# A trunk layer on eight cores: the second group's convolution wholly on VectorE, LayerNorm's last tile later, a wide closing norm

## The chip, the cores and the metric

The kernel runs on all 8 cores of one Trainium2 chip, each core on its own prompt sequence. The metric is the device time in microseconds of the slowest core. Before the change it is 1175.68 us, the median of 3 runs.

## What is computed

One layer of a decoder trunk: a SwiGLU block, a mixing block of two head groups, a second SwiGLU block, a closing RMSNorm.

```python
x = x + 0.5 * swiglu(rmsnorm(x, g1), w1g, w1u, w1d)
h = rmsnorm(x, gm)
z = h @ w_in + b_in
u = z[..., :C_CONV] * jax.nn.sigmoid(z[..., C_CONV:2 * C_CONV])
c = depthwise_causal_conv(u_ext, w_dw, b_dw)          # 31 taps, 512 channels
c = jax.nn.silu(layernorm(c, ln_g, ln_b))
q = multiscale_pool(p_ext, pos0, w_pool, pool_scale)
x = x + jnp.concatenate([c, q], axis=-1) @ w_out + b_out
x = x + 0.5 * swiglu(rmsnorm(x, g2), w2g, w2u, w2d)
y = rmsnorm(x, norm_final)
```

The width is 1024, the hidden width 2816. A core has 2064 prompt positions and 64 sample positions.

## The kernel before

**Tiling.** Channels lie on the partitions, positions on the free axis. The positions of a core are cut into two groups: group 0 has 1024 columns in two tiles of 512, group 1 has 1104 columns (1040 of the prompt and 64 of the samples) in three tiles of 368. The stream x goes in chunks of 128 channels by one tile; a tile has 8 chunks. Chunks are named by the phase that makes them, with group, tile and channel block: ("d1", G, t, d) behind the first SwiGLU, ("out", G, t, d) behind the mixing block, ("d2", G, t, d) behind the second SwiGLU. Between phases they lie in DRAM (`xr`) and in a pool of slots in on-chip memory.

**Order.** Every engine has its own program, written out by hand, and the engines meet at semaphores. TensorE runs: gate/up of group 0, its down phase, the projection z of group 0, gate/up and down of group 1, z of group 1, the diagonal products `conv(1)`, `out_phase(0)`, then second SwiGLU's gate/up of group 0, its down phase, `out_phase(1)`, gate/up and down of group 1. A unit is one output chunk in a PSUM bank. In the down and out phases there are two banks (`psd`), so unit n waits until VectorE has taken unit n-2 out of its bank (the function `residual`, signal `v_x`).

**The convolution.** For every position it is a sum of 31 products of a channel's weight with the shifted tile `ubuf`. Four channel blocks c = 0 to 3, of 1040 columns each in group 1. VectorE does one tap as one instruction over 1040 columns, in `conv(count)`, which takes the next `count` of the list `conv_order`. The running sum of group 1 lies in `c32`, which shares its memory with the input of z, so that it is free only when z is done. The first KH taps ("early" ones) of c = 0 and 1 therefore go to `head`, other memory, while z still runs. For c = 2 and 3, TensorE does the first 4 taps (PEK) as products with a diagonal matrix behind z, and ScalarE copies them out of PSUM; VectorE goes on from tap 4. All taps must be done by chunk 8 of the down phase of ("d2", 0), where LayerNorm's statistics of group 1 start.

**LayerNorm.** For each tile: ScalarE copies and squares, TensorE sums, VectorE makes the variance (`ln_var`), ScalarE takes the root, VectorE multiplies (`ln_prod`, `ln_scale`) and subtracts (`ln_shift`), the latter two over all four channel blocks in one instruction, and ScalarE applies silu (`ln_out`). `beside_second(n)` sets behind which chunk of the down phase each of these stands. `out_phase(1)` begins on VectorE with `ln_shift(1, 2)`, on ScalarE with `ln_out(1, 2)`. The input of the last gate/up phase (`copy_chunk`) shares its memory with the sums in `c32` too, and waits for `ln_out(1, 2)`.

**Closing norm.** At the end ScalarE makes the factor `rr` of the last tile (`root`), VectorE multiplies each of the 8 chunks by it and by the gain (`normalise`, one instruction a chunk), and ScalarE's and SyncE's queues store four chunks each.

**Names in the rows.** L1128 and L1121 are convolution taps, L1071 the residual of an out phase, L1082 that of a down phase, L1094 the adding of squares, L1063 `normalise`, L1210, L1215, L1221 and L1227 LayerNorm's var, prod, scale and shift, L635 the diagonal products, L655 the out units, L562 and L567 gate/up and z, L586 the norm's sums, L833 and L835 `root`, L886 `ln_out`, L524 a store of y.

## Time and profile before

| | us |
|---|---|
| median of 3 runs, slowest core | 1175.68 |
| the profiled execution, its own time | 1175.56 |
| its span, core 5, first to last instruction | 1174.0 |
| spans of the 8 cores | 1170.5 to 1174.0 |
| TensorE busy / VectorE busy | 1137.5 / 775.4 |
| ScalarE busy / GpSimd busy | 363.0 / 82.9 |

The profile is of one execution on its slowest core. The span is the time between its first and last instruction; 1.56 us of the execution's own time lie around it. PE is TensorE, DVE is VectorE, ACT is ScalarE, POOL is GpSimd, SP is SyncE. A busy share is a mean over stages, so the rows further down show single places.

### The profile page before, as it was taken

How to read it: one execution, taken by the hardware profiler on the slowest of the kernel's cores; microseconds unless marked ns; L12 is line 12 of the kernel's file. 1: busy time of each engine (PE TensorE's matmuls, PEld its weight loads, DVE VectorE, ACT ScalarE, POOL GpSimd, SP SyncE). 2: the span in 40 equal slices, each digit the busy share in tenths (PEclk: the TensorE clock that was granted, in tenths of full speed). 3: DMA queues.
4: the chain of work that ended last, by engine and by line, in shares of the span. 5: the costliest groups of instructions: out<-in, count | busy, mean ns of one | idle time of the engine just before them, and what ended most of it. 6: DMA issues, size and time to landing. Idle time of an engine off the chain costs nothing.

```text
span 1174.0 us, 19354 instructions; the slowest of 8 cores (1170.5 to 1174.0 us)
## 1 busy us (share of the span) xinstructions
PE 1137.5 (97%) x6289; PEld 614.8 (52%) x6289; DVE 775.4 (66%) x1120; ACT 363.0 (31%) x629; POOL 82.9 (7%) x159
## 2 busy tenths in 40 slices
PE   6999999999999999999999999999989999999996
PEld 3444444444566666666653444444445666666663
DVE  3445555655999999655676989998366544443345
ACT  3323431143213111153644123111476422211121
POOL 1100000010000000001000000000000100000000
PEclk8999999999999999999998999999999999999998
DMA  8999764597444444139896944445328998444022
GB/s 202 172 192 181 156 140 135 108 200 151 74 71 73 72 73 72 60 100 180 139 250 162 214 82 75 78 74 90 54 89 259 189 212 184 73 72 73 1 72 103
DMA packets 63695, 145.42 MB, mean 124 GB/s; under 512 B 7760, under 2 KB 31312, under 8 KB 63568
## 3 DMA queue, kind: packets, MB, share of 16 engines
q0 software_dynamic: 22448, 80.91, 41.6%
q1 hardware_dynamic: 24304, 37.85, 12.0%
q10 hardware_dynamic: 16848, 25.44, 6.0%
q8 instruction: 54, 0.88, 0.3%
q14 instruction: 41, 0.34, 0.1%
HBM read 198.64 MB, written 27.65 MB: 193 GB/s over the span
## 4 chain that ended last, share of the span: by engine, by line
PE 90%; DVE 3%; DMA 3%; ACT 2%; issue 2%; SPq 0%; ACTq 0%; DVEq 0%
PE psu L567 29%; PE psg L562 28%; PE psd L616 27%; PE psd L655 4%; DMA sb_xc<-xh 2%; DVE sb_xa L1063 1%; PE pss L586 1%; DMA y<-sb_xc 1%; DMA sb_xc<-xr 0%; ACT sb_xa L886 0%; ACT L833 0%; PE psg L676 0%; PE psd L665 0%; PE psu L677 0%; DVE sb_xc L1063 0%
## 5 line engine op out<-in xcount | busy, mean ns | idle before, releaser
L616 PE MATMUL psd<-sb_h,sb_w 128*128 128x368 bf16 (+1 forms) x1760 | 319.7, 343 | 0.0
L616 PEld LDWEIGHTS psd<-sb_h,sb_w 128*128 128x128 bf16 x1760 | 172.2, 98 | 144.2
L1029 DVE TENSOR_TENSOR sb_h<-psu,sb_sg 128x368 bf16<-128x368 f32 (+1 forms) x220 | 131.9, 600 | 121.9 <-ACT sb_sg L771 68.5
L567 PE MATMUL psu<-sb_xb,sb_w 128*128 128x368 bf16 x1200 | 211.5, 319 | 0.4 <-ACT sb_sg L790 0.4
L562 PE MATMUL psg<-sb_xb,sb_w 128*128 128x368 bf16 x1200 | 211.5, 319 | 0.3 <-ACT sb_sg L788 0.3
L562 PE MATMUL psg<-sb_xa,sb_w 128*128 128x512 bf16 x800 | 192.9, 382 | 12.2 <-DMA sb_w<-wgu 5.2
L567 PE MATMUL psu<-sb_xa,sb_w 128*128 128x512 bf16 x800 | 191.6, 383 | 2.4 <-DVE sb_h L1029 2.3
L562 PEld LDWEIGHTS psg<-sb_xb,sb_w 128*128 128x128 bf16 x1200 | 117.3, 98 | 70.9 <-issue 0.9
L567 PEld LDWEIGHTS psu<-sb_xb,sb_w 128*128 128x128 bf16 x1200 | 117.3, 98 | 70.2 <-issue 0.7
L562 PEld LDWEIGHTS psg<-sb_xa,sb_w 128*128 128x128 bf16 x800 | 78.6, 98 | 110.3 <-issue 20.3
L567 PEld LDWEIGHTS psu<-sb_xa,sb_w 128*128 128x128 bf16 x800 | 78.5, 98 | 98.3 <-issue 6.2
L1128 DVE SCALAR_TENSOR_TENSOR sb_xa<-sb_u,sb_consts,sb_xa 128x1024 f32<-128x1024 bf16 x104 | 129.3, 1279 | 0.0
L771 ACT ACTIVATE sb_sg<-sb_sg 128x368 f32<-128x368 f32 (+1 forms) x110 | 61.3, 558 | 211.2 <-DVE sb_sg L1041 211.1
L779 ACT ACTIVATE sb_sg<-psg 128x368 f32<-128x368 f32 (+1 forms) x110 | 57.7, 526 | 212.0 <-PE psg L562 185.5
L1128 DVE SCALAR_TENSOR_TENSOR sb_xb<-sb_u,sb_consts,sb_xb 128x1040 f32<-128x1040 bf16 x96 | 120.0, 1298 | 0.0
L1041 DVE TENSOR_TENSOR sb_sg<-psg,sb_u 128x368 f32<-128x368 f32 (+1 forms) x110 | 66.0, 600 | 58.9 <-PE psg L562 53.4
L813 ACT ACTIVATE sb_sq<-sb_xc 128x368 bf16<-128x368 f32 (+1 forms) x90 | 49.4, 553 | 148.5 <-DVE sb_xc L1080 76.5
L1433 POOL DMA_DIRECT2D sb_w<-wgu x88 | 47.0, 539 | 603.6 <-PE psu L567 381.9
L1078 DVE SCALAR_TENSOR_TENSOR sb_sg<-psd,sb_u 128x368 f32<-128x368 f32 (+1 forms) x40 | 24.1, 602 | 67.7 <-PE psd L616 67.7
L1082 DVE SCALAR_TENSOR_TENSOR sb_xc<-psd,sb_xc 128x368 f32<-128x368 f32 (+1 forms) x40 | 24.1, 602 | 63.4 <-PE psd L616 63.4
L813 ACT ACTIVATE sb_acc<-sb_xc 128x512 bf16<-128x512 f32 (+1 forms) x41 | 23.5, 572 | 81.8 <-DVE sb_xc L1082 45.9
L1433 POOL DMA_DIRECT2D sb_w<-wd x44 | 23.3, 529 | 294.6 <-PE psu L567 287.8
(140 smaller groups left out, 688.0 us busy)
## 6 DMA issues: line engine op xcount, KB each, us to landing
sb_w<-wgu POOLq DMA_DIRECT2D x88, 512.0 KB, 10.9
sb_w<-wd POOLq DMA_DIRECT2D x44, 512.0 KB, 5.6
sb_xc<-x SPq DMA_DIRECT2D x48, 184.0 KB, 14.9
sb_xc<-xr SPq DMA_DIRECT2D x30, 256.0 KB, 14.9
xr<-sb_xc ACTq DMA_DIRECT2D x28, 256.0 KB, 2.6
sb_w<-win POOLq DMA_DIRECT2D x12, 512.0 KB, 9.3
xr<-sb_xc ACTq DMA_DIRECT2D x32, 184.0 KB, 3.6
sb_xc<-xr SPq DMA_DIRECT2D x23, 184.0 KB, 21.7
```

The lines of the kernel that those rows point to most:

```text
L562: ins = e.matmul(psg[pair][:, 0:N], lhsT=gu_w(n, 0, kc), rhs=xT[G][:, kc, c0:c0 + N], start=(kc == 0), stop=(kc == KC - 1))
L567: ins = e.matmul(psu[pair][:, 0:N], lhsT=gu_w(n, 1, kc), rhs=xT[G][:, kc, c0:c0 + N], start=(kc == 0), stop=(kc == KC - 1))
L616: ins = e.matmul(psd[DNO[x] % 2][:, 0:N], lhsT=flat_w(n0, flat), rhs=h[:, j, c0:c0 + N], start=(j == 0), stop=(j == JC - 1))
L655: ins = e.matmul(psd[DNO[x] % 2][:, 0:N], lhsT=w, rhs=src, start=(k == 0), stop=(k == KC - 1))
L771: e.activation(out=dst[:, 0:N], in_=dst[:, 0:N], func=AF.Silu).then_inc(a_g.s, 1)
L779: e.activation(out=dst[:, 0:N], in_=psg[UNIT_NO[u] % 2][:, 0:N], func=AF.Silu).then_inc(a_g.s, 1)
L813: e.activation(out=square_of(ch), in_=xs(ch), func=AF.Square).then_inc(a_sq.s, 1)
L1029: e.tensor_tensor(out=h[:, j, c0:c0 + N], in0=psu[UNIT_NO[u] % 2][:, 0:N], in1=sg_t[k][:, 0:N], op=ALU.mult).then_inc(v_un.s, 1)
L1041: e.tensor_tensor(out=sg_t[k % NSG][:, 0:N], in0=psg[UNIT_NO[u] % 2][:, 0:N], in1=rru[:, c0:c0 + N], op=ALU.mult).then_inc(v_gs.s, 1)
L1078: e.scalar_tensor_tensor(out=part, in0=psd[DNO[x] % 2][:, 0:N], scalar=0.5, in1=rru[:, c0:c0 + N], op0=ALU.mult, op1=ALU.mult).then_inc(v_ ...
L1128: ins = e.scalar_tensor_tensor(out=acc, in0=ubuf[:, c, k:k + Np], scalar=cc(C_WDW + c * CONV_W + k), in1=was, op0=ALU.mult, op1=ALU.add)
L1433: e.dma_start(out=ring[n % NW][:, :], in_=w_src(n), max_dma_last_dim=8192).then_inc(d_w[n % NW].s, 16)
```

## The change

The change has five parts.

- The diagonal products are gone (PEK is zero): 24 matmuls, their weights' load and six ScalarE copies. VectorE does the 8 taps instead. Early taps of group 1 are 12 a channel block, where they were 8, and `out_phase(0)` has 2 taps among its units, where it had 4. Two more taps stand at chunk 7 of the down phase of ("d2", 0).
- LayerNorm's last tile: `ln_prod` and `ln_scale` move from chunk 15 of the down phase to behind the first residual of `out_phase(1)`, `ln_shift` behind the second, and `ln_out(1, 2)` on ScalarE behind the squares of the first two chunks.
- The copies of chunks ("out", 1) for the last gate/up by VectorE stand four chunks later (CLAG); ScalarE's first one stands behind `ln_out(1, 2)`.
- In every down phase the squares' adding lags by one chunk instead of two for the last two chunks; the last down phase had that for its last three.
- The closing norm: ScalarE multiplies each chunk of the last tile by its gain in place behind its square, and VectorE then multiplies four chunks at a time by `rr`, in two instructions. The slots of the last tile are made contiguous for it, one chunk of the tile before moves to a gate buffer, and each half is one store, the first from ScalarE's queue, the second from SyncE's.

```diff
-PEK = ((0, 0, 0, 0), (0, 0, 4, 4))
-KH = 8
+PEK = ((0, 0, 0, 0), (0, 0, 0, 0))
+KH = (8, 12)
 LAG = 2
+CLAG = 4
...
+            room = (range(NX, NX + NXE), (*range(KC, NX), NX + NXE + 1), range(KC))
+            slot[ch] = room[ch[2]][ch[3]]
...
+        def store_quad(e, i):
+
+            c, n = TILES[1][2]
+            c += COL0[1] - NMETA
+            e.wait_ge(v_y.s, v_y.at(i))
+            e.dma_start(out=y[4 * i:4 * i + 4, :, c:c + n].rearrange("d p n -> p d n"), in_=quad(i)).then_inc(d_y[i].s, 16)
...
-            conv(1)
             out_phase(0)
...
+                if ch[:3] == ("d2", 1, 2):
+                    e.wait_ge(a_sq.s, a_sq.at(ch))
+                    e.activation(out=xs(ch), in_=xs(ch), func=AF.Identity, scale=cc(C_GF + ch[3])).then_inc(a_gf.s, 1)
+                if ch[0] in ("d1", "out"):
+                    store(e, ch)
...
+                    if (G, n) == (1, 1):
+                        ln_out(1, 2)
+                        for i in (0, 1):
+                            copy_late(("out", 1, 0, i))
...
-            for d in range(1, KC, 2):
-                store_y(e, ("d2", 1, 2, d))
+            store_quad(e, 0)
...
-                elif n == 15:
-                    ln_prod(1, 2)
-                    ln_scale(1, 2)
...
-                    lag = 1 if (kind, G) == ("d2", 1) and n >= len(seq) - 3 else LAG
+                    lag = 1 if n >= len(seq) - 2 else LAG
...
-                if G == 1:
-                    ln_shift(1, 2)
...
+                    if G == 1 and n == 0:
+                        ln_prod(1, 2)
+                        ln_scale(1, 2)
+                    if G == 1 and n == 1:
+                        ln_shift(1, 2)
+                    if G == 1 and n >= CLAG and seq[n - CLAG] in v_xn.value:
+                        copy_chunk(seq[n - CLAG])
...
-                    if G == 0 and n in ((1, 5, 9, 13) if KH == 8 else (1, 5)):
+                    if G == 0 and n in (1, 5):
                         conv(1)
...
-            conv(2 * KH - 6)
+            conv(2 * KH[1] - 6)
             e.wait_ge(pe_u.s, pe_u.at(z_units(1)[-1]))
             sample_new(0)
             out_phase(0)
...
-            for d in range(KC):
-                normalise(("d2", 1, 2, d))
+            e.wait_ge(a_rs.s, a_rs.at(("d2", 1, 2)))
+            for i in range(2):
+                e.wait_ge(a_gf.s, a_gf.at(4 * i + 3))
+                e.tensor_tensor(out=quad(i), in0=quad(i), in1=rr[:, 0:TILES[1][2][1]].unsqueeze(1).broadcast_to([128, 4, TILES[1][2][1]]), op=ALU.mult).then_inc(v_y.s, 1)
```

The first place is VectorE's program at the end of z of group 1 and the start of `out_phase(0)`. `sb_h<-sb_u,sb_consts,sb_h` are early taps, `sb_usext` and the row `128x64` are the sample convolution, `sb_sg<-psd` the first two residuals. Before:

```order
L1160 SCALAR_TENSOR_TENSOR sb_usext<-sb_usnew,sb_consts,sb_usext 128x16x3 x4
L1128 SCALAR_TENSOR_TENSOR sb_h<-sb_u,sb_consts,sb_h 128x1040 x10
L1162 SCALAR_TENSOR_TENSOR sb_xb<-sb_usnew,sb_consts,sb_usext 128x64 x4
L1071 SCALAR_TENSOR_TENSOR sb_sg<-psd,sb_consts,sb_sg 128x512 x2
L1128 SCALAR_TENSOR_TENSOR sb_xb<-sb_u,sb_consts,sb_h 128x1040
```

In the changed kernel, at the same place:

```order
L1184 SCALAR_TENSOR_TENSOR sb_usext<-sb_usnew,sb_consts,sb_usext 128x16x3 x4
L1152 SCALAR_TENSOR_TENSOR sb_h<-sb_u,sb_consts,sb_h 128x1040 x18
L1186 SCALAR_TENSOR_TENSOR sb_xb<-sb_usnew,sb_consts,sb_usext 128x64 x4
L1095 SCALAR_TENSOR_TENSOR sb_sg<-psd,sb_consts,sb_sg 128x512 x2
L1152 SCALAR_TENSOR_TENSOR sb_xb<-sb_u,sb_consts,sb_h 128x1040
```

Eight more taps stand in front of the first residual.

The second place is VectorE's program at the end of the down phase of ("d2", 0) and the start of `out_phase(1)`. The last `sb_xc<-psd,sb_xc` is chunk 15's residual, `sb_usext<-psd` the first residuals of the out phase, `128x4x368` scale and shift. Before:

```order
L1210 SCALAR_TENSOR_TENSOR sb_sg<-psu,sb_sg 128x368
L1082 SCALAR_TENSOR_TENSOR sb_xc<-psd,sb_xc 128x512
L1094 TENSOR_TENSOR sb_acc<-sb_acc,sb_sq 128x512
L1215 TENSOR_TENSOR sb_sg<-psg,sb_sg 128x368
L1221 TENSOR_TENSOR sb_xb<-sb_xb,sb_sg 128x4x368
L1094 TENSOR_TENSOR sb_acc<-sb_acc,sb_sq 128x512
L1227 TENSOR_TENSOR sb_xb<-sb_xb,sb_sg 128x4x368
L1071 SCALAR_TENSOR_TENSOR sb_usext<-psd,sb_consts,sb_usext 128x368 x2
```

In the changed kernel:

```order
L1234 SCALAR_TENSOR_TENSOR sb_sg<-psu,sb_sg 128x368
L1106 SCALAR_TENSOR_TENSOR sb_xc<-psd,sb_xc 128x512
L1118 TENSOR_TENSOR sb_acc<-sb_acc,sb_sq 128x512
L1095 SCALAR_TENSOR_TENSOR sb_usext<-psd,sb_consts,sb_usext 128x368
L1239 TENSOR_TENSOR sb_sg<-psg,sb_sg 128x368
L1245 TENSOR_TENSOR sb_xb<-sb_xb,sb_sg 128x4x368
L1095 SCALAR_TENSOR_TENSOR sb_usext<-psd,sb_consts,sb_usext 128x368
L1251 TENSOR_TENSOR sb_xb<-sb_xb,sb_sg 128x4x368
L1087 SCALAR_TENSOR_TENSOR sb_xc<-sb_xc,sb_consts,sb_rr 128x512
```

The first residual stands ahead of prod and scale, the second ahead of shift; the third comes behind shift and one `normalise`.

The third place is the end of ScalarE's program, from the last chunk's square on. Before:

```order
L813 ACTIVATE sb_acc<-sb_usext 128x368
L524 DMA y<-sb_xc 128x368 x4
L833 ACTIVATE sb_rr<-pss,sb_epsc 128x368
L835 ACTIVATE sb_rr<-sb_rr 128x368
L524 DMA y<-sb_xc 128x368 x3
```

In the changed kernel:

```order
L828 ACTIVATE sb_acc<-sb_xc 128x368
L834 ACTIVATE sb_xc<-sb_xc,sb_consts 128x368
L529 DMA y<-sb_xc 128x368 x3
L529 DMA y<-sb_sg 128x368
L857 ACTIVATE sb_rr<-pss,sb_epsc 128x368
L859 ACTIVATE sb_rr<-sb_rr 128x368
L540 DMA y<-sb_xc 128x4x368
```

The gain's multiplication stands between the square and the four stores of the tile before, and the closing stores are one here and one on SyncE's queue.

## Rows read from the trace of the kernel before

**Rows 1.** The page: its first line, and each engine's busy time and share.

```profile
span 1174.0 us, 19354 instructions; the slowest of 8 cores (1170.5 to 1174.0 us)
...
PE 1137.5 (97%) x6289; PEld 614.8 (52%) x6289; DVE 775.4 (66%) x1120; ACT 363.0 (31%) x629; POOL 82.9 (7%) x159
```

**Rows 2.** Timeline of TensorE: start, duration in us, instruction, count, [idle before <-releaser].

```profile
596.88 1.42 PE L635 MATMUL psd<-sb_u,sb_w 128*128 128x368 bf16 x8
598.48 2.90 PE L635 MATMUL psd<-sb_u,sb_w 128*128 128x304 bf16 x16 [0.18 <-ACT sb_xb L849]
601.62 1.02 PE L655 MATMUL psd<-sb_xa,sb_w 128*128 128x512 bf16 x4 [0.23 <-ACT sb_xb L849]
...
605.07 1.03 PE L655 MATMUL psd<-sb_xa,sb_w 128*128 128x512 bf16 x4
```

**Rows 3.** Timeline of VectorE, end of z and out phase 0.

```profile
586.71 12.21 DVE L1128 SCALAR_TENSOR_TENSOR sb_h<-sb_u,sb_consts,sb_h 128x1040 f32<-128x1040 bf16 x10
598.83 0.87 DVE L1162 SCALAR_TENSOR_TENSOR sb_xb<-sb_usnew,sb_consts,sb_usext 128x64 f32<-128x64 f32 x4
603.61 0.75 DVE L1071 SCALAR_TENSOR_TENSOR sb_sg<-psd,sb_consts,sb_sg 128x512 f32<-128x512 f32 x1 [3.91 <-PE psd L655]
...
628.13 1.30 DVE L1128 SCALAR_TENSOR_TENSOR sb_xb<-sb_u,sb_consts,sb_xb 128x1040 f32<-128x1040 bf16 x1
```

**Rows 4.** Timeline of TensorE, first gate/up unit behind out phase 0.

```profile
632.22 0.38 PE L562 MATMUL psg<-sb_xa,sb_w 128*128 128x512 bf16 x1 [0.88 <-DVE sb_xa L1063]
...
634.54 1.25 PE L562 MATMUL psg<-sb_xa,sb_w 128*128 128x512 bf16 x2 [1.28 <-DVE sb_xa L1063]
636.20 0.59 PE L562 MATMUL psg<-sb_xa,sb_w 128*128 128x512 bf16 x1 [0.41 <-DVE sb_xa L1063]
```

**Rows 5.** Stretches: engines' busy us, then PEclk (granted clock), DMA share, GB/s.

```profile
880.40:883.50 3.10, 3.10 (x11) 1.43 (x10) 2.04 (x4) 2.48 (x6) 0.00 (x0) 0.50 0.26 95
634.60:641.20 6.60, 6.11 (x14) 1.98 (x15) 2.15 (x4) 1.89 (x3) 0.00 (x0) 0.50 1.00 183
1168.00:1172.40 4.40, 0.00 (x0) 0.00 (x0) 2.98 (x6) 0.00 (x0) 0.00 (x0) 0.50 0.92 340
```

**Rows 6.** Timeline of VectorE, chunk 15 of the down phase and out phase 1.

```profile
873.42 0.69 DVE L1082 SCALAR_TENSOR_TENSOR sb_xc<-psd,sb_xc 128x512 f32<-128x512 f32 x1 [2.22 <-PE psd L616]
...
875.00 1.69 DVE L1221 TENSOR_TENSOR sb_xb<-sb_xb,sb_sg 128x1472 f32<-128x1472 f32 x1
...
876.94 1.68 DVE L1227 TENSOR_TENSOR sb_xb<-sb_xb,sb_sg 128x1472 f32<-128x1472 f32 x1
878.54 1.10 DVE L1071 SCALAR_TENSOR_TENSOR sb_usext<-psd,sb_consts,sb_usext 128x368 f32<-128x368 f32 x2
```

**Rows 7.** Timeline of TensorE, third and fifth unit of out phase 1.

```profile
879.29 0.78 PE L655 MATMUL psd<-sb_h,sb_xa 128*128 128x368 bf16 x4 [3.48 <-DVE sb_usext L1071]
...
883.89 0.79 PE L655 MATMUL psd<-sb_h,sb_xa 128*128 128x368 bf16 x4
```

**Rows 8.** The chain that ended last: start, duration in us, what.

```profile
891.18 6.16 DMA y<-sb_xc
897.47 4.90 DMA sb_xc<-xr
```

**Rows 9.** Timeline of TensorE behind the first down phase.

```profile
256.97 0.59 PE L586 MATMUL pss<-sb_acc,sb_ones_ln 128*128 128x512 bf16 x2 [1.69 <-DVE sb_acc L1094]
```

**Rows 10.** Timelines of ScalarE and VectorE at the end of the program.

```profile
1163.52 1.84 ACTq L524 DMA_DIRECT2D y<-sb_xc  x4
1165.52 0.57 ACT L833 ACTIVATE sb_rr<-pss,sb_epsc 128x368 f32<-128x368 f32 x1 [1.56 <-DVE sb_xc L1063]
...
1166.79 3.68 DVE L1063 SCALAR_TENSOR_TENSOR sb_xc<-sb_xc,sb_consts,sb_rr 128x368 f32<-128x368 f32 x7 [2.20 <-ACT sb_rr L835]
...
1171.06 0.34 ACTq L524 DMA_DIRECT2D y<-sb_usext  x1
```

**Rows 11.** The stores of y in the last 24 us: time from issue to landing.

```profile
DMA to landing us min/median/max: 1.9/2.0/2.4
```

More of the change, by code:

```diff
@@ L434, in build_program @@
                     xn_order = [ch for ch in xn_order if ch[:2] != ("out", 1)]
-                    for n, ch in enumerate(chunks("out", 1)):
-                        xn_order += [ch] if ch not in BY_ACT else []
+                    seq = chunks("out", 1)
+                    for n in range(len(seq) + CLAG):
+                        xn_order += [seq[n - CLAG]] if n >= CLAG and seq[n - CLAG] not in BY_ACT else []
                         xn_order += [late.pop(0)] if 1 <= n < 7 else []
@@ L440, in build_program @@
                 xn_order += [("d2", 0, 0, d) for d in range(2)]
+        a_gf = sig("a_gf", range(KC))
+        v_y = sig("v_y", range(2))
+        d_y = [sig(f"d_y{i}", range(1), 16) for i in range(2)]
         v_const = sig("v_const", range(4))
@@ L1113, in conv @@
                     Np = NP[G]
[L1114 removed]
+                    early = c < 2 and k < KH[G]
                     acc = head[c][:, 0:Np] if early else c32[G][:, c, 0:Np]
[L1116 to L1117 removed]
+                    was = head[c][:, 0:Np] if c < 2 and k <= KH[G] else acc
+                    if (c < 2 and k == KH[G]) or (c >= 2 and k == 0):
                         e.wait_ge(pe_u.s, pe_u.at(z_units(G)[-1]))
@@ L1317, in out_phase @@
                     normalise(("out", 0, 0, KC - 1))
+                else:
+                    for ch in seq[-CLAG:]:
+                        if ch in v_xn.value:
+                            copy_chunk(ch)
             e.memset(epsc[:, :], EPS).then_inc(v_const.s, 1)
```

40 lines of the change are left out of this document (17 added, 23 removed).

## The prediction, made before the changed kernel was run

> **What bounds the kernel now.** I read the page's busy times first: TensorE works 1137.5 of 1174.0 us [rows 1]. So 36.5 us at most are to be had from waits; a change that takes work from TensorE gains that work only where nothing else then ends last. Then I read the timelines of TensorE and VectorE side by side at the places the change touches. The reader should see four. Behind z of group 1, TensorE does diagonal products from 596.88 to 601.62 and then out units at 1.73 us each, 605.07 less 601.62 halved [rows 2]; VectorE meanwhile runs ten early taps, finishes at 599.7 and then idles 3.91 us until the first unit is there [rows 3]. That idle time is the cover under which the change puts taps. At the end of the same out phase TensorE waits for VectorE's normalised chunks, 0.88, 1.28 and 0.41 us in the rows shown [rows 4], and the granted clock is 0.50, that is 1.2 GHz, for 6.6 us around it [rows 5]. At out phase 1 it waits 3.48 us for a residual that stands behind LayerNorm's last scale and shift [rows 6, 7], and the clock is again at 0.50 for 3.1 us right behind [rows 5]. At the end come VectorE's eight closing multiplications and the stores [rows 10].
>
> **Part 1: the diagonal products and the 18 taps.** Gone from TensorE: 596.88 to 601.62, 4.7 us [rows 2]. The first two out units then run from 596.88 to 596.88 + 2 x 1.73 = 600.3. The third needs the first residual. On VectorE the run of early taps starts at 586.71 as before and has 18 taps at (598.83 - 586.71)/10 = 1.21 us: to 608.5. The sample rows take 0.87 [rows 3], to 609.4, and the residual 0.7, to 610.1. The third unit starts at about 610.2, where it started at 605.07 [rows 2]. So the 4.7 us taken away are more than given back: TensorE stands for 9.9 us, and the phase is 5.1 us later. The idle 3.9 us of before were no cover: with the diagonal products gone the first unit is done 4.7 us sooner, so ten taps would just fit and each further one is a wait. The start of the third unit would break even with about four taps fewer. The loads of x, the output weights and the second residual are not late: the residual of chunk 1 follows within 0.7 us, when its unit is long done. **+5.1 us.**
>
> A wait of 9.9 us also costs the clock. After 3.48 us of waiting the rows show 1.2 GHz for 3.1 us of full work, after the broken waits of [rows 4] for 6.6 us [rows 5]. Half of a stretch of dense work at 1.2 GHz is lost: 1.6 to 3.3 us. A wait nearly three times as long will surely lower the clock, and the out units behind it are dense (VectorE needs about 1 us for each, TensorE 1.73), so I take the middle, **+2.4 us**; bounds 1.6 and 3.3.
>
> The two taps that leave the out phase stood behind its tenth and fourteenth chunk. The later one, from 628.13 [rows 3], stood in front of seven of the eight normalisations on which TensorE waits [rows 4], with VectorE busy from it to the last of them. These come 1.2 us earlier: **-1.2 us**. If the shorter wait also keeps the clock at 2.4 GHz, half of 636.2 to 641.2 comes on top, 2.5 us. Most of the wait remains, so I count 0.3 of it, together **-1.5**; bounds -1.2 and -3.7. The two taps more in the down phase of ("d2", 0) stand where VectorE waits for TensorE and cost nothing; without that cover they would be 2.4 us.
>
> **Part 2: LayerNorm's last tile.** Chunk 15's residual ends at 874.0 [rows 6]. With the adding of squares VectorE is there at 874.4, when the first out unit is just done, and the first residual ends at 875.2. The third unit was ready for its bank at 879.29 - 3.48 = 875.8 [rows 7] and now starts there. But the work is only moved. Prod (0.5) and scale (1.6) run to 877.4, the second residual to 878.0: the fourth unit waits for it, about 1.2 us, and by my estimate 0.3 us more for a sum that needs ScalarE's square of chunk 15, which stands behind LayerNorm's silu of tile 1. Then shift 1.6, one normalisation 0.7 and the third residual 0.5: 880.8. The fifth unit starts at 880.9 where it started at 883.89: 3.0 us earlier. The stores of y behind the normalisations, and the loads into their slots, follow. This chain, 6.16 and then 4.90 us of DMA [rows 8], sets units 13 to 16, and its first link is ScalarE's issue behind the square of chunk 7, also 2.9 us earlier. ScalarE's silu of the last tile ends about 0.9 us later than before (shift ends at 879.6, not 878.6), with the squares of two chunks done ahead of it, so it holds nothing. Against this: two waits of 1.5 and 0.9 us in four may lower the clock as the one of 3.48 did, and cost half of 3.1 again. I take **-2.7**; bounds -1.2 (clock falls, loads don't follow wholly) and -3.2. The copies four chunks later end about 0.3 us behind where they did, ahead of a first gate/up unit that isn't waited for: nothing.
>
> **Part 3: the lag.** In the first down phase the sum's last addition now stands ahead of two normalisations, and TensorE's wait of 1.69 us [rows 9] shrinks by 1.1. But the next thing late is unchanged: ScalarE's two table loads, the root, and eight normalisations for z, which start from chunk 15's square. That chain moves by about 0.15 us. **-0.2**; bounds 0 and -0.35. The other down phases show no such wait.
>
> **Part 4: the closing norm.** ScalarE's program gets a wait for its own square and a multiplication ahead of the four stores of the tile before. Their issue took 1.84 us from 1163.52, and the root's first step came at 1165.52, right behind [rows 10]; I add 0.5, the time of such an instruction on 368 columns (0.57 in [rows 10]). So `rr` and VectorE's start move from 1166.79 to 1167.3. A multiplication over 4 x 368 columns has a row, scale with 1.69 us [rows 6]; two take 3.3 and end at 1170.6, where eight narrow ones ended at 1171.0. Instructions are saved, time hardly. The stores lose: the first data are ready at 1169.0, not 1167.4, and the last store carries 754 kB, not 188. At the 340 GB/s of the closing stretch [rows 5] it needs 2.2 us instead of 0.55, less the 0.4 won: +1.3. By the whole amount, 1.51 MB at 340 GB/s is 4.4 us behind a start 1.6 us later: +1.6. **+1.4**; bounds -0.4 (it lands in 1.9 us as the small ones do [rows 11]) and +2.0. The Trainium skill, "DMA: Bandwidth & Descriptors", section "Anatomy of one DMA", has a fixed part of about 2.0 us and bytes over 436 GB/s for a transfer issued by GpSimd. By it 188 kB would take 2.4 us and 754 kB 3.7, so the end would come 0.9 us later and the sum be +4.0, not +4.5; the trace's 1.9 to 2.4 us for the small stores agree roughly, and a large one no row shows.
>
> **The sum.** 5.1 + 2.4 - 1.5 - 2.7 - 0.2 + 1.4 = +4.5 us. Against the profiled execution's own 1175.56 (span 1174.0, 1.56 around it; 0.12 below the median of 1175.68) that gives 1180.1. All bounds at their low ends give -0.9, 1174.6; at their high ends +8.0, 1183.6.
>
> **The rivals.**
> - *The waits cancel.* The clock is back after 1.6 us lost, the fall at 634.6 disappears (-3.7), LayerNorm gives 3.0 and the stores cost 0.5: +0.3, 1175.9. For it: the clock's stretches differ by a factor of two in [rows 5]. Against: several things must go well. Chance 0.15.
> - *The wait isn't there and the change does what it removes.* -4.7 - 1.5 - 2.7 - 0.2 + 1.4 = -7.7, 1167.9. It would need taps under 0.8 us; ten equal ones took 1.21. Chance 0.03.
> - *Out phase 1 gains nothing.* The wait is split in two, the clock falls there, and the DMA chain stays: +1.5 there, 3.3 for the clock behind the taps, stores +2.0: 5.1 + 3.3 - 1.2 + 1.5 + 2.0 = +10.7, 1186. Chance 0.08.
> - *Slower by over 2%: the clock stays at 1.2 GHz through out phase 0.* Fourteen units at 3.46 instead of 1.73 us are +24.2 instead of 2.4: 1201.9. It decides if each unit has a wait of its own behind the long one. VectorE's 1 us a unit speaks against it. Chance 0.02.
>
> **The numbers.** The forecast, a slowdown of 1 to 8 us, has 0.72. The range 1174.6 to 1184.0 holds it and the first rival, and leaves out the other three and a little more. About 2% is what a measurement of this kernel can tell from no change. No case but the last reaches it; for what none of them has I keep 0.01 on either side: faster by over that 0.01, within 0.96, slower 0.02 + 0.01 = 0.03.
>
> **What would show it.** In the changed profile: one wait of 9 to 10 us on TensorE's third out unit of phase 0 with VectorE's first residual as releaser; granted clock 0.50 there and for 3 to 7 us behind; 0.4 to 0.6 us less wait before the first gate/up unit behind it, ended 1.2 us sooner; in out phase 1 two waits of 1 to 2 us instead of 3.48; two multiplications of 1.69 us at the end with the last instruction 3.5 to 4.5 us behind the second. It is wrong if the first wait is under 5 us, or if the clock stays at 2.4 GHz there.

## The result and the profile after

The changed kernel takes 1180.97 us, the median of 6 runs (1179.02 to 1182.2), beside 1175.68 for the kernel before, measured with it. The ratio is 1.0036, 95% interval [1.0022, 1.0049]: slower by about 4 us, and less than 2%. The forecast was 1180.1 us, within 1174.6 to 1184.0. Every time from here on is a median of fast runs: in some runs the cores of one die show a lower granted clock and take longer, and the expectations still count these in, as in the 1170.3 us of the kernel with ten taps, which is 1169.63 here.

| | before | after |
|---|---|---|
| profiled execution, its own time, us | 1175.56 | 1180.89 |
| its span, slowest core, us | 1174.0 (core 5) | 1179.0 (core 4) |
| TensorE busy, us | 1137.5 | 1133.9 |
| VectorE busy, us | 775.4 | 782.5 |

The page's first line and busy times, which answer [rows 1]:

```profile
span 1179.0 us, 19304 instructions; the slowest of 8 cores (1172.2 to 1179.0 us)
...
PE 1133.9 (96%) x6265; PEld 613.7 (52%) x6265; DVE 782.5 (66%) x1122; ACT 365.0 (31%) x631; POOL 82.0 (7%) x158
```

TensorE has 24 matmuls and 3.6 us less to do, and its span is 5.0 us longer. So its idle time grew by 8.6 us. TensorE's timeline on core 4, the place of [rows 2], shows where:

```profile
597.70 1.03 PE L671 MATMUL psd<-sb_xa,sb_w 128*128 128x512 bf16 x4
598.56 1.03 PE L671 MATMUL psd<-sb_q,sb_w 128*128 128x512 bf16 x4
609.40 1.87 PE L671 MATMUL psd<-sb_xa,sb_w 128*128 128x512 bf16 x4 [9.81 <-DVE sb_sg L1095]
611.06 1.91 PE L671 MATMUL psd<-sb_q,sb_w 128*128 128x512 bf16 x4
612.76 1.91 PE L671 MATMUL psd<-sb_xa,sb_w 128*128 128x512 bf16 x4
614.47 1.29 PE L671 MATMUL psd<-sb_q,sb_w 128*128 128x512 bf16 x4
615.59 1.03 PE L671 MATMUL psd<-sb_xa,sb_w 128*128 128x512 bf16 x4
```

The third out unit waits 9.81 us, and the same four matmuls then take 1.87 to 1.91 us instead of 1.03. VectorE's timeline names what it waits for, beside [rows 3]:

```profile
585.79 21.91 DVE L1152 SCALAR_TENSOR_TENSOR sb_h<-sb_u,sb_consts,sb_h 128x1040 f32<-128x1040 bf16 x18
607.62 0.86 DVE L1186 SCALAR_TENSOR_TENSOR sb_xb<-sb_usnew,sb_consts,sb_usext 128x64 f32<-128x64 f32 x4
608.40 1.40 DVE L1095 SCALAR_TENSOR_TENSOR sb_sg<-psd,sb_consts,sb_sg 128x512 f32<-128x512 f32 x2
```

Eighteen taps of 1.22 us stand without a gap ahead of the first residual. The stretches of the changed kernel, in the columns of [rows 5]:

```profile
609.40:614.50 5.10, 5.10 (x13) 1.80 (x14) 2.37 (x3) 1.68 (x3) 0.00 (x0) 0.50 0.44 154
614.80:620.00 5.20, 5.20 (x25) 2.39 (x24) 2.30 (x4) 1.26 (x2) 0.00 (x0) 0.98 0.38 149
642.30:645.50 3.20, 3.20 (x9) 1.16 (x8) 0.00 (x0) 1.88 (x2) 0.00 (x0) 0.50 1.02 188
883.50:886.50 3.00, 1.95 (x12) 1.11 (x13) 3.00 (x4) 2.28 (x6) 0.00 (x0) 1.00 0.17 63
1174.00:1178.00 4.00, 0.00 (x0) 0.00 (x0) 0.57 (x1) 0.00 (x0) 0.00 (x0) 0.50 1.00 374
```

Behind the long wait the granted clock is 0.50, that is 1.2 GHz, for 5.1 us and then back at 2.4. It falls once more behind the waits at 640. In out phase 1 (the row from 883.50) it is now at 2.4, where [rows 5] has 1.2.

**One table for all kernels.** Which core is the slowest of an execution is partly chance: the first unit of z alone starts between 259 and 264 us on the eight cores of one run. So from here on I cut each core's span at fixed units in TensorE's timeline and take the median over the eight cores:

- A: from the end of z of group 1 to the first gate/up unit behind out phase 0 (diagonal products included)
- B: from there to the second SwiGLU's first down unit of group 0
- C: from the first unit of out phase 1 to the first gate/up unit behind it
- D: from the last statistics matmul to the end

All stretches between these differ by under 0.1 us from kernel to kernel, apart from the one up to z of group 1, in which the lag is changed. Its effect shows from the first gate/up unit behind the first down phase to the first unit of z of group 0: 9.82 us before, 9.80 in e1_taps_only, and 9.28 in all eleven kernels that have the new lag, within 0.25 on every core.

| kernel | A | B | C | D | ratio to before, interval |
|---|---|---|---|---|---|
| before | 33.65 | 160.80 | 41.46 | 10.49 | |
| after | 40.67 | 159.43 | 38.73 | 11.42 | 1.0036 [1.0022, 1.0049] |
| e1_taps_only | 40.91 | 159.49 | 41.32 | 10.50 | 1.0055 [1.0042, 1.0067] |
| e2_ten_early | 29.45 | 159.75 | 37.54 | 11.39 | 0.9941 [0.9928, 0.9953] |
| e3_fourteen | 36.29 | 159.61 | 37.59 | 11.42 | 1.0004 [0.9994, 1.0014] |
| e4_filler | 38.90 | 159.48 | 39.62 | 11.51 | 1.0029 [1.0018, 1.0040] |
| e5_narrow_close | 29.45 | 159.50 | 39.08 | 10.68 | 0.9935 [0.9921, 0.9948] |
| e6_root_first | 29.44 | 159.57 | 38.35 | 10.71 | 0.9940 [0.9925, 0.9954] |
| e7_ln_back | 29.45 | 159.54 | 40.28 | 11.23 | 0.9951 [0.9938, 0.9963] |
| e8_late_taps | 29.19 | 160.52 | 38.07 | 11.45 | 0.9944 [0.9932, 0.9957] |
| e9_early_root | 29.44 | 157.03 | 39.52 | 10.75 | 0.9904 [0.9891, 0.9918] |
| e10_wide_root | 29.44 | 159.56 | 37.96 | 9.97 | 0.9918 [0.9905, 0.9930] |
| e11_both | 29.44 | 156.01 | 38.25 | 9.96 | 0.9903 [0.9888, 0.9918] |

After less before is +7.02, -1.37, -2.73 and +0.93, and -0.54 for the lag: +3.3 us. The medians of the runs differ by 5.3, the ratio says 4.2 (2.6 to 5.8). The stretches are those of the median core, the time is that of the slowest.

C is the noisy one: it holds loads of 5 to 6 us in a chain, and in one run (e2_ten_early) it is 36.4 us on one core and 41.0 on another. A, B and D are repeated by unchanged code within 0.3.

### The profile page after: what moved, and what is told of

It reads as the page before. It is cut to its first block, busy times and chain, and to the rows that moved or that the text cites. A ratio compares the mean times of both kernels' runs of the same rounds, so it can differ in the third digit from the quotient of the medians.

```text
span 1179.0 us, 19304 instructions; the slowest of 8 cores (1172.2 to 1179.0 us)
## 1 busy us (share of the span) xinstructions
PE 1133.9 (96%) x6265; PEld 613.7 (52%) x6265; DVE 782.5 (66%) x1122; ACT 365.0 (31%) x631; POOL 82.0 (7%) x158
## 4 chain that ended last, share of the span: by engine, by line
PE 88%; issue 3%; DMA 3%; DVE 3%; ACT 2%; DVEq 0%; ACTq 0%; SPq 0%
PE psu L583 29%; PE psg L578 28%; PE psd L632 27%; PE psd L671 3%; DMA sb_xc<-xh 2%; DVE sb_xa L1087 1%; PE pss L602 1%; DMA sb_xc<-xr 1%; DMA y<-sb_xc 0%; PE psu L693 0%; PE psd L681 0%; PE psg L692 0%; DVE sb_h L1152 0%; ACT sb_xa L910 0%; DVEq L291 0%
## 5 line engine op out<-in xcount | busy, mean ns | idle before, releaser
L1152 DVE SCALAR_TENSOR_TENSOR sb_h<-sb_u,sb_consts,sb_h 128x1040 f32<-128x1040 bf16 (+1 forms) x36 | 44.1, 1287 | 0.0
```

The costliest lines, as they stand in the source:

```text
L1152: ins = e.scalar_tensor_tensor(out=acc, in0=ubuf[:, c, k:k + Np], scalar=cc(C_WDW + c * CONV_W + k), in1=was, op0=ALU.mult, op1=ALU.add)
```

## The experiments

The number of taps in VectorE's run ahead of the first residual is 10 in the kernel before and 18 after. "Ten" and "fourteen" below are counts of that run, in the code 8 and 10 early taps a channel block; where an expectation says "ten early taps per chunk", the run of ten is meant.

### e1_taps_only: the first part alone

```diff
-PEK = ((0, 0, 0, 0), (0, 0, 4, 4))
-KH = 8
+PEK = ((0, 0, 0, 0), (0, 0, 0, 0))
+KH = (8, 12)
...
-            conv(1)
             out_phase(0)
...
-                    if G == 0 and n in ((1, 5, 9, 13) if KH == 8 else (1, 5)):
+                    if G == 0 and n in (1, 5):
                         conv(1)
```

This is the kernel before with the diagonal products gone and the taps as in the change; LayerNorm, the lag and the closing norm are those of before.

> The kernel before with the first part of the change alone: no diagonal products, 12 early taps a channel block, 2 taps in out phase 0. Theory (the 18-tap run holds the third out unit, and the clock falls in the wait): the time from the end of z to the first gate/up is 40.7 us as in the changed kernel, against 33.65 before; gate/up is 1.4 us shorter; the whole 5 to 6 us slower than before, about 1182. Rival (the loss lies in the closing norm and its large stores): this kernel is 4 to 5 us faster than before, as much as the diagonal products took.

Measured: 1183.19 us, ratio 1.0055, that is 6.5 us (4.9 to 7.9) slower. The prediction's terms for this part are 5.1 + 2.4 - 1.5 = +6.0. A and B moved as in the full change, +7.26 and -1.31, C and D did not move. So the slowdown is the first part's, and the rest of the change takes some of it back.

### e2_ten_early and e3_fourteen: shorter runs of taps

Both are the full change with fewer early taps. The taps taken out go into the out phase (two more, behind chunks 3 and 7, in the kernel with ten) and into the down phase of ("d2", 0).

```diff
-KH = (8, 12)
+KH = (8, 8)
...
-                if n < 8:
-                    conv(3 - n % 2 if n < 7 else len(pending["conv"]))
+                if n < 9:
+                    conv(3 if n < 8 else len(pending["conv"]))
...
-                    if G == 0 and n in (1, 5):
+                    if G == 0 and n in (1, 3, 5, 7):
```

> The changed kernel with 10 taps in the early run instead of 18 (KH 8), four taps in out phase 0 at chunks 1, 3, 5, 7, and the eight others in the down phase of (d2, 0): three behind each of the chunks 0 to 7, two behind chunk 8. Theory: no wait on the third out unit, end of z to gate/up 28.9 us (33.65 less 4.74); the down phase keeps its 81.0 us, since VectorE idles 11 us up to its chunk 8; the whole 1168 to 1170. Rival (eight taps more must be waited for somewhere, they only move): the wait appears in the down phase, which grows by 3 to 10 us, and the time stays at 1175 or more.

> The changed kernel with 14 taps in the early run (KH 10), two in out phase 0, the four others in the down phase of (d2, 0), three behind each of the chunks 0 to 7. Theory: the wait on the third out unit is 9.8 - 4 x 1.21 = 5.0 us; with the clock's 2 to 2.8 us the time from z to gate/up is 35.5 to 36.5 us; the whole about 1176. Rival (the wait isn't set by the taps' number): 9.8 us as in the changed kernel.

Measured: 1169.63 us (ratio 0.9941) with ten, 1177.03 (1.0004) with fourteen. Ten taps leave no wait at the third unit, on core 4 at 602.60:

```profile
600.60 1.03 PE L671 MATMUL psd<-sb_xa,sb_w 128*128 128x512 bf16 x4
601.46 1.03 PE L671 MATMUL psd<-sb_q,sb_w 128*128 128x512 bf16 x4
602.60 1.02 PE L671 MATMUL psd<-sb_xa,sb_w 128*128 128x512 bf16 x4
```

A is 29.45, 4.2 us under before, close to the 4.7 us of diagonal products taken away. The eight taps that now stand in the down phase cost nothing there, since no stretch but those of the table changed, so the rival is refuted. With fourteen, TensorE's timeline on core 4 has

```profile
596.59 1.03 PE L671 MATMUL psd<-sb_xa,sb_w 128*128 128x512 bf16 x4
...
605.17 1.86 PE L671 MATMUL psd<-sb_xa,sb_w 128*128 128x512 bf16 x4 [4.96 <-DVE sb_sg L1095]
606.83 1.91 PE L671 MATMUL psd<-sb_q,sb_w 128*128 128x512 bf16 x4
608.53 1.35 PE L671 MATMUL psd<-sb_xa,sb_w 128*128 128x512 bf16 x4
```

Its third unit starts 8.6 us behind z, against 605.07 - 596.88 = 8.2 in [rows 2]: the break-even of "about four taps fewer" holds for that unit. But A is 2.6 us longer than before, not 0.4, because the clock is lowered behind the 4.96 us of waiting. The clock's price is in the step from no wait to a wait: from ten taps to fourteen A grows by 6.84 us, of which 4.96 are the wait; from fourteen to eighteen by 4.38, where four taps are 4.9.

### e4_filler: the same wait, with TensorE kept busy

```diff
+                    if (G, n) == (0, 2):
+                        e.wait_ge(a_g.s, a_g.at(z_units(1)[-1]))
+                        e.wait_ge(a_b.s, a_b.at(z_units(1)[-1]))
+                        for _ in range(40):
+                            e.matmul(psu[1][:, 0:512], lhsT=ones_ln[:, :], rhs=wout_b[:, 0:512], start=True, stop=True)
                     out(G, t, d)
```

The full change, with 40 matmuls whose result is not used ahead of the third out unit.

> The changed kernel with 40 matmuls of 512 columns put on TensorE behind the second out unit, into a gate/up bank that is free, whose result nobody reads. They take 8.6 us at 2.4 GHz, inside the wait of 9.8. Theory (the wait lowers the clock and 2 to 2.8 us are lost behind it): the granted clock stays 1.0 from 597 to 625, z to gate/up falls from 40.7 to 38.2 us and the whole by 2 to 2.5 us. Rival (the clock costs nothing at this place, since VectorE sets the pace of the first units): no change from the changed kernel.

```profile
601.32 8.80 PE L727 MATMUL psu<-sb_xa,sb_ones_ln 128*128 128x512 bf16 x40
611.30 1.02 PE L671 MATMUL psd<-sb_xa,sb_w 128*128 128x512 bf16 x4 [1.19 <-DVE sb_sg L1100]
```

The matmuls fill 8.8 us of the wait, and the third unit's four take 1.02 us, not 1.87. The unit itself starts at the same place: 13.44 us behind the end of z here (597.86), 13.43 in the changed kernel (595.97), both on core 4. So only the clock differs. The granted clock over 595 to 625 us, in this kernel and in the changed one:

```profile
595.00:625.00 30.00, 28.81 (x140) 13.42 (x139) 25.45 (x32) 7.07 (x14) 0.53 (x1) 1.00 0.71 211
```

```profile
595.00:625.00 30.00, 20.19 (x84) 8.67 (x82) 22.71 (x29) 6.49 (x12) 0.53 (x1) 0.83 0.63 187
```

A is 38.90, so the wait alone costs 38.90 - 33.65 = 5.25 us and the clock 40.67 - 38.90 = 1.8 more. Core by core of the changed kernel the clock cost 1.4 to 2.7, and 2.7 on core 4, the slowest. The whole time, 1180.12, can't be told from the changed kernel's: the intervals overlap, and C was 0.9 us longer in this run. The reading rests on A alone.

### e5_narrow_close, e6_root_first, e10_wide_root: the closing norm

e5 is the kernel with ten taps and the closing norm of before. e6 and e10 have one edit more, e6 from e5 and e10 from the kernel with ten taps and the wide norm: the root stands ahead of ScalarE's stores of the tile before.

```diff
+                    if (f, G, t, d) == (1, 1, 2, KC - 1):
+                        root(("d2", 1, 2))
                     if (f, G) == (1, 1) and t and d >= 5:
...
-            root(("d2", 1, 2))
```

> The kernel with ten early taps per chunk (1170.3 us), with the closing norm of the kernel before: eight normalisations of one chunk each and eight stores of one chunk, instead of two products over four chunks and two stores. Theory: the wide closing norm costs time at the very end, 11.42 us from the last statistics matmul to the end against 10.49 with the narrow one, so this run ends 10.5 us after it and takes about 1169.4. Rival: the 0.9 us is chance between runs of different cores, the stretch stays at 11.4 and the time at 1170.3.

> As the run with ten early taps and the narrow closing norm, and the root of the last tile's statistics stands on ScalarE one unit earlier in the written order, ahead of the stores it still has to issue for the tile before. In the profile of the changed kernel those stores take ScalarE's queue for about 1.3 us (three issues from 1167.94) while the root waits. Theory: they lie on the closing chain, so the stretch from the last statistics matmul to the end falls by another 0.9 us, to 9.6, and the time to about 1168.5. Rival: the root isn't what ends the chain (the last transfers are, which share the queues' bandwidth with the delayed stores), and the time stays at 1169.4.

> The first kernel with ten taps in the run (1170.3 us, wide closing norm), with the root of the last tile one place earlier on ScalarE, ahead of the four stores of the tile before. With narrow stores this moved the root 0.8 us forward and the end not at all, since 384 GB/s of stores then ran for 4 us. Theory: in the wide norm the transfers wait for the multiplications (74 to 105 GB/s until the second of them is done), so there the root is on the chain and the stretch from the last statistics matmul to the end falls by 0.8 us, from 11.4 to 10.6. Rival: the displaced four stores run into the two wide ones, the bytes bind here too, and it stays at 11.4.

Measured for D: wide 11.39, narrow 10.68, narrow with the early root 10.71, wide with the early root 9.97. The times are 1169.63, 1169.33, 1170.64 and 1167.71 us. The first three can't be told apart by them; the last has a ratio of 0.9918 [0.9905, 0.9930] against 0.9941 [0.9928, 0.9953] for the first, and these intervals overlap only at their edge. So by D the wide norm costs 0.7 us with the root where it was, where the theory had 0.9; with narrow stores the root's place is worth nothing, so the rival holds there; and with wide ones it is worth 1.4 us. The 0.8 expected was the root's gain with narrow stores; with wide ones VectorE's first multiplication starts 1.44 us sooner.

ScalarE's and VectorE's timelines of the changed kernel show the queue, beside [rows 10]:

```profile
1167.26 0.51 ACT L828 ACTIVATE sb_acc<-sb_xc 128x368 bf16<-128x368 f32 x1 [2.22 <-DVE sb_xc L1104]
1167.87 0.60 ACT L834 ACTIVATE sb_xc<-sb_xc,sb_consts 128x368 f32<-128x368 f32 x1
1167.94 1.33 ACTq L529 DMA_DIRECT2D y<-sb_xc  x3
1169.36 0.42 ACTq L529 DMA_DIRECT2D y<-sb_sg  x1
1169.94 0.57 ACT L857 ACTIVATE sb_rr<-pss,sb_epsc 128x368 f32<-128x368 f32 x1 [1.47 <-issue]
```

```profile
1171.28 3.29 DVE L1448 TENSOR_TENSOR sb_xc<-sb_xc,sb_rr 128x1472 f32<-128x1472 f32 x2 [2.88 <-ACT sb_rr L859]
```

The root waits 1.47 us for nothing but ScalarE's own store issues. The stretches of the narrow kernel with the early root (core 5, from its last statistics matmul at 1156.36), and of the wide one (core 4, from 1155.99):

```profile
1159.36:1161.36 2.00, 0.00 (x0) 0.00 (x0) 2.00 (x5) 0.00 (x0) 0.00 (x0) 0.50 1.04 384
1161.36:1163.36 2.00, 0.00 (x0) 0.00 (x0) 1.44 (x3) 0.00 (x0) 0.00 (x0) 0.50 1.06 384
1163.36:1165.36 2.00, 0.00 (x0) 0.00 (x0) 0.00 (x0) 0.00 (x0) 0.00 (x0) 0.50 0.75 281
```

```profile
1158.99:1160.99 2.00, 0.00 (x0) 0.00 (x0) 2.00 (x2) 0.00 (x0) 0.00 (x0) 0.50 0.82 294
1160.99:1162.99 2.00, 0.00 (x0) 0.00 (x0) 0.60 (x1) 0.00 (x0) 0.00 (x0) 0.50 1.02 380
1162.99:1164.99 2.00, 0.00 (x0) 0.00 (x0) 0.00 (x0) 0.00 (x0) 0.00 (x0) 0.50 0.99 372
```

In the kernel with ten taps and the root behind the stores (core 4, last statistics matmul at 1155.36) the same place reads

```profile
1158.36:1160.36 2.00, 0.00 (x0) 0.00 (x0) 1.25 (x1) 0.51 (x1) 0.00 (x0) 0.60 0.19 60
1160.36:1162.36 2.00, 0.00 (x0) 0.00 (x0) 2.00 (x2) 0.00 (x0) 0.00 (x0) 0.50 0.28 105
```

With narrow stores the queues move 384 GB/s as soon as the multiplications run: bytes set when the last store lands. The early root of the wide norm lets its transfers begin while the displaced stores run, and closes the gap of 60 to 105 GB/s.

Why the wide norm with the early root then ends 0.7 us ahead of the narrow one, for the same bytes, shows once D is cut at the landing of the last store of y. The times are us behind the last statistics matmul, medians of the eight cores:

| kernel | first multiplication | last store lands | end | between the last two |
|---|---|---|---|---|
| before | 3.08 | 9.38 | 10.49 | 1.10 |
| after | 3.75 | 11.03 | 11.42 | 0.39 |
| e2_ten_early | 3.75 | 11.01 | 11.39 | 0.39 |
| e5_narrow_close | 3.08 | 9.32 | 10.68 | 1.33 |
| e6_root_first | 2.24 | 9.37 | 10.71 | 1.33 |
| e10_wide_root | 2.31 | 9.58 | 9.97 | 0.39 |

The wide stores land later in every pair. What they win comes behind the landing. SyncE's program ends with one wait for each signal of the list `(*d_st, *d_y, d_old, d_new)`. From the landing of the last store on, e6 (core 5) and e10 (core 4) have these waits (count, ns of one, first and last start):

```profile
L1544 SPq EVENT_SEMAPHORE  x22: 17/17/17, 1165.4 to 1166.5; - x22
L1547 SPq EVENT_SEMAPHORE  x3: 17/17/17, 1165.7 to 1165.8; - x3
```

The last narrow store is signalled in the middle of `d_st`, and 21 waits that are long fulfilled follow it, one each 0.05 us. The wide stores have signals of their own, `d_y`, near the end of the list. So the wide norm costs 1.7 us in the landing (11.01 against 9.32) and wins 0.9 in the waits behind it. By my estimate from these rows, narrow stores with the list in another order would end about 1 us sooner; no run has that.

### e7_ln_back: LayerNorm's last tile where it was

The kernel with ten taps, and `ln_prod(1, 2)`, `ln_scale(1, 2)`, `ln_shift(1, 2)`, `ln_out(1, 2)` and the copies (CLAG = 0) as before.

```diff
-CLAG = 4
+CLAG = 0
...
+                elif n == 15:
+                    ln_prod(1, 2)
+                    ln_scale(1, 2)
...
+                if G == 1:
+                    ln_shift(1, 2)
                 for n, ch in enumerate(seq):
...
-                    if G == 1 and n == 0:
-                        ln_prod(1, 2)
-                        ln_scale(1, 2)
-                    if G == 1 and n == 1:
-                        ln_shift(1, 2)
```

> The kernel with ten early taps per chunk (1170.3 us), with LayerNorm's last tile and the copies of out phase 1 where the kernel before has them, ahead of the phase. Theory: the later LayerNorm alone shortens out phase 1, which goes back from 37.5 to about 41.3 us on the median core, so the time is about 1173.5 (2.7 to 3.8 more). Rival: the phase is bound by the loads of the stored chunks (one of 6.30 us ends a wait of 3 us in it in both kernels), its length differs between runs by that alone, and the time stays within 1 us of 1170.3.

Measured: C is 40.28 against 37.54, +2.7, and the time 1171.02 against 1169.63, +1.4 with overlapping intervals. The 37.54 is the lowest C of the ten kernels with the new order, whose mean is 38.5, so these two numbers alone don't decide it. The start of the phase's fifth unit does, as it comes ahead of the loads that make C noisy. Counted from the phase's first unit it is 10.2 to 10.6 us on the eight cores of this kernel, 10.4 to 11.9 on those of the other two with the old order, and 7.80 or 7.81 on all 80 cores of the ten with the new one. The medians are 10.50 here and 10.74 before. So the order alone is worth 2.7 us at the fifth unit, and the rest of the phase is 29.7 to 31.8 us whatever the order. The theory holds for the stretch; the whole time, 1171.02, falls short of its 1173.5 and lies within the rival's 1 us. Over all kernels the means of C with the old and the new order are 2.6 us apart. TensorE's waits in the phase, in this kernel (core 2):

```profile
871.21 1.38 PE L671 MATMUL psd<-sb_h,sb_xa 128*128 128x368 bf16 x4 [3.34 <-DVE sb_usext L1093]
890.34 0.32 PE L602 MATMUL pss<-sb_acc,sb_ones_ln 128*128 128x368 bf16 x1 [2.21 <-DVE sb_acc L1116]
```

and in the changed kernel (core 4), at the place of [rows 7]:

```profile
878.38 0.79 PE L671 MATMUL psd<-sb_h,sb_xa 128*128 128x368 bf16 x4
...
883.68 0.38 PE L602 MATMUL pss<-sb_acc,sb_ones_ln 128*128 128x512 bf16 x1 [1.19 <-ACT sb_acc L828]
...
886.18 0.78 PE L671 MATMUL psd<-sb_h,sb_xa 128*128 128x368 bf16 x4 [0.87 <-DVE sb_psx L1095]
...
901.65 0.44 PE L602 MATMUL pss<-sb_acc,sb_ones_ln 128*128 128x368 bf16 x1 [3.15 <-DVE sb_acc L1118]
```

One wait of 3.34 us became two of 1.19 and 0.87. Behind the one wait the granted clock is 0.50 for 3.4 us or more on all 24 cores of the three kernels with the old order; behind the two it stays at 1.00 on all 80 of the others. The last wait of each kernel is for a stored chunk that comes back from DRAM: VectorE's residual at 900.64 in the changed kernel stands 3.93 us for the load. The chain of waits of the changed kernel has, at the place of [rows 8],

```profile
889.24 4.83 DMA y<-sb_xc
894.18 6.30 DMA sb_xc<-xr
```

These two transfers add up to 11.13 us where they were 11.06, so their length explains no difference. They end 22.1 us behind the phase's first unit, where those of [rows 8] ended 29.2 behind theirs (873.15 on that core), so they may be a different link of the chain.

### e8_late_taps: the taps of out phase 0 where they were

```diff
-                    if G == 0 and n in (1, 3, 5, 7):
+                    if G == 0 and n in (1, 5, 9, 13):
```

> The kernel with ten early taps per chunk (1170.3 us), with the taps that are done during out phase 0 at its chunks 1, 5, 9 and 13 as in the kernel before, instead of 1, 3, 5 and 7. Theory: a tap at the thirteenth chunk stands on VectorE ahead of the normalisations that the next stage's first matmuls wait for, and costs its own 1.2 to 1.4 us there: out phase 0 and the start of the stage behind it grow by 1.3 us, the time to about 1171.6. Rival: the gain of that stretch came from there being fewer taps at all, not from where they stand, and the time stays at 1170.3.

Measured: B is 160.52 against 159.75, +0.8; A is 0.26 shorter; the time is 1170.06 us against 1169.63, no different. TensorE's waits for the normalised chunks are 0.88, 0.29, 1.28, 0.29 and 0.41 us here (core 4), and 1.28, 0.29 and 0.62 with the taps earlier. That is 0.96 us more in sum. The kernel before has the first set on its core 4, with 0.62 at the end, so its late tap cost 3.36 less 2.19, 1.17 us of waiting, a tap's length. In B it is 0.8: the sign is the theory's, the size two thirds of it, and with the shorter A the net is +0.5, which the times can't show.

### e9_early_root and e11_both: what is left behind out phase 0

In e9, built on e5, ScalarE makes the root of the first tile behind chunk 1 of the second tile instead of 2, and the normalisations begin behind chunk 3 instead of 4.

```diff
-                    if t and d == (4 if G else 2):
+                    if t and d == (4 if G else 1):
...
-                    if G == 0 and t and d >= 4:
-                        for i in (0,) if d == 4 else (2 * d - 9, 2 * d - 8):
+                    if G == 0 and t and 3 <= d < 7:
+                        for i in (0,) if d == 3 else (2 * d - 7, 2 * d - 6):
```

> The kernel with ten taps in the run and the narrow closing norm (1169.3 us), and in out phase 0 ScalarE makes the root of the first tile one chunk earlier, and VectorE's eight normalisations of it stand one chunk earlier each (behind chunks 3 to 6 of the second tile instead of 4 to 7). In its profile TensorE waits 1.28, 0.29 and 0.62 us in the first gate/up unit behind the phase for the last three of them, and then runs at 1.2 GHz for one unit on six of eight cores (the stage is 159.5 us there and 158.08 on the others). Theory: these waits and the clock's fall are what is left of the place where the predicted gain for the late tap lay; without them the stage gu to dn is about 155.9 on all cores and the time 1165.7. Rival: a wait of about the same size comes up at the out units instead, since VectorE needs 2.3 us for each of the last four chunks and TensorE 1.73, and the time stays at 1169.3.

Measured: 1166.54 us, ratio 0.9904, and B is 157.03 or 157.04 on all eight cores, 2.5 us less on the median core. (The clock fell on seven of the eight cores of e5; the six of the expectation are those of the changed kernel.) The theory's 155.9 was not reached, since one wait remained, ended by the eighth normalisation, which stood behind the last residual and two additions. The clock did not fall behind it on any core:

```profile
624.48 1.67 PE L578 MATMUL psg<-sb_xa,sb_w 128*128 128x512 bf16 x7
627.90 0.38 PE L578 MATMUL psg<-sb_xa,sb_w 128*128 128x512 bf16 x1 [1.74 <-DVE sb_xa L1085]
628.11 1.89 PE L583 MATMUL psu<-sb_xa,sb_w 128*128 128x512 bf16 x8
```

e11 puts this edit on e10, with the eighth normalisation ahead of the last residual.

```diff
-                        for i in (0,) if d == 3 else (2 * d - 7, 2 * d - 6):
+                        for i in ((0,), (1, 2), (3, 4), (5, 6, 7))[d - 3]:
...
-                if G == 0:
-                    normalise(("out", 0, 0, KC - 1))
-                else:
+                if G == 1:
```

> The wide norm with the early root, the normalisations of out phase 0 one chunk earlier, and the eighth of them ahead of the last residual instead of behind it and two additions. With narrow stores the earlier seven left one wait of 1.74 us, ended by the eighth, which ran from 627.00 where it could run from 625.43. Theory: the parts add up: the wait falls to about 0.2 us, the stage gu to dn from 157.0 to about 155.5, the closing stretch is 10.0, and the time is 1166.6 less 0.75 less 1.5, about 1164.3. Rival: the last residual comes 0.7 us later and with it the second tile's last square and the statistics matmul behind the first gate/up unit, so the wait moves to that matmul and the stage stays at 157.0; the time is then 1165.8.

Measured: 1164.56 us, ratio 0.9903 [0.9888, 0.9918], 11 us under the kernel before and 16 under the changed one. By the ratio it is no faster than e9 (0.9904), each beside the kernel before as run with it, so its gain over e9 rests on the stretches: B is 156.01 on all cores and D 9.96. The wait is 0.16 us:

```profile
629.38 0.38 PE L578 MATMUL psg<-sb_xa,sb_w 128*128 128x512 bf16 x1 [0.16 <-DVE sb_xa L1088]
```

B fell by 1.0 where 1.5 was expected, though the wait fell by 1.58. Part of the rest shows at the second tile's chunks some 11 us on: three waits of 0.29 us stand there (core 0), where two of 0.28 and 0.29 stood. The second tile's chain is next in line, though at its chunks and not at the statistics matmul that the rival named. The time is 0.3 above the theory's and 1.2 below the rival's.

## Why the prediction held, term by term

The time came out inside the range. Three of its steps were off: the clock's price was taken to grow with the wait, the lag's gain lies outside its bounds, and the closing norm's term came near only with the help of something that it had left out.

| term | predicted | measured, from |
|---|---|---|
| third unit of out phase 0 later | +5.1 | +5.25, A of e4 less before |
| clock behind it | +2.4 (1.6 to 3.3) | +1.8 median core, 1.4 to 2.7 by core |
| a late tap less | -1.5 | -1.37, B; -0.8 by the edit alone, e8 |
| LayerNorm's last tile | -2.7 | -2.73, C; -2.7 by the edit alone at the fifth unit, e7 |
| lag | -0.2 (-0.35 to 0) | -0.54, from the first down phase to z, every core |
| closing norm | +1.4 (-0.4 to +2.0) | +0.93, D; +0.7 by the edit alone, e5 |
| sum | +4.5 | +3.3 by the stretches of the median core; +5.3 by the medians, +4.2 by the ratio |

**The wait** was read rightly from two rows. The first unit starts when z ends, the first residual when 18 taps are done. A wait "of 9 to 10 us" was forecast, and 9.81 stands there. The rival that the wait isn't there is refuted on all cores.

**The clock** was mis-sized on the median core and nearly right on the slowest, 2.7 us on core 4. The prediction took the middle of two lengths of slow clock seen behind shorter waits. Its upper one, the 6.6 us of [rows 5], was a single core's: behind the waits of [rows 4] the slow clock lasts 6.8 us on core 5 and 3.4 on the other seven. What it did not see is that the price hardly depends on the wait's length: 4.96 us of waiting (e3) cost as much as 9.81. With fourteen taps A is 2.6 above before, of which the unit's delay explains 0.4.

**The late tap** missed in one sentence that no term rests on: the waits before the first gate/up unit shrank by 1.17 us in all, not by "0.4 to 0.6". The term itself, 1.2 and a little, holds for the whole change; by the edit alone (e8) it is 0.8 in B. The rival's 3.7, a clock that no longer falls there, did not come in the changed kernel: it still fell on six of eight cores (B is 158.07 on the two where it didn't, 159.3 to 159.8 on the others). It came in e9, when the waits went down to one.

**The lag** was mis-sized. The wait of 1.69 us in [rows 9] is gone, and on core 4 TensorE waits for ScalarE ahead of z instead:

```profile
261.51 1.89 PE L578 MATMUL psg<-sb_xa,sb_w 128*128 128x512 bf16 x8 [0.97 <-ACT sb_sg L794]
```

So the wait moved, as forecast, but z comes 0.54 us sooner and not 0.15. The chain from chunk 15's square to z, of which the prediction said that it moves by about 0.15, takes 7.30 us where it took 7.47, 0.17 less. The other 0.37 is the square itself, 1.98 us behind the first gate/up unit instead of 2.35, as VectorE takes chunk 15's residual that much sooner; the prediction did not count this. No run changes the lag alone, but every kernel with the new lag shows this and neither of the two with the old one does.

**LayerNorm** went as worked out: the fifth unit starts 6.84 us behind the end of chunk 15's residual (886.18 less 879.34, which is 878.65 + 0.69 in VectorE's timeline; 6.9 was worked out), where it was 9.8. The waits were forecast as 1.5 and 0.9 us, the first ended by a sum that needs ScalarE's square, and the rows have 1.19, at that sum, and 0.87. What it left open, a fall of the clock behind two shorter waits, did not happen: 1.00 from 883.50 to 886.50. The rival that out phase 1 gains nothing is refuted by this.

**The closing norm** came near by luck. The multiplications and their start are right: 3.29 us for two. Of the last landing the prediction made it +1.3 by one way of counting and +1.6 by another, and it moved by 1.65 us (11.03 against 9.38). But it took the end to follow the landing at an unchanged distance, and this shrank by 0.7 us, from 1.10 to 0.39, as fewer waits stand behind the last signal. No row of before gave that distance. The landings of the two large stores:

```profile
y<-sb_xc ACTq DMA_DIRECT2D x1, 736.0 KB, 3.4
y<-sb_xc SPq DMA_DIRECT2D x1, 736.0 KB, 4.0
```

That is 3.4 and 4.0 us from issue to landing. The rule quoted beside this term, from the Trainium skill, "DMA: Bandwidth & Descriptors", section "Anatomy of one DMA", is one for transfers issued by GpSimd; by my estimate it gives 3.7 us for such a store, between the two that the trace has. Its +0.9 for the end equals the +0.93 of D only by chance, as 0.7 us were won behind the landing. The prediction also treated the norm as an edit of its own, while its cost hangs on the root's place: 0.7 us more than the narrow one behind the stores, 0.7 less ahead of them.

**The rivals.** "The waits cancel" needed a small clock cost, no fall at 634 and cheap stores. Two of three were nearly so (1.8, 0.93), and the third was not; the interval of the ratio excludes it narrowly, 1.0022 at its low end where it needs 1.0003. "The clock stays low" is refuted: it is back after 5 us.

## What to carry to other kernels

Before you move work from a busy engine to an idle one, work out when the idle time would begin after the move. Here the 3.9 us that VectorE was idle were the shadow of the very work that was taken away, and the same edit with ten taps in the run instead of eighteen is 11 us faster. A saving in instructions at a kernel's end is worth what it moves the last transfer: look first at what stands on the queue ahead of the chain, and at what the program still waits for behind it.
